# A trunk order with the state-space products sent beside the projections, and state outputs of two groups in one product

### What is the reference?

```python
h = rms_norm(x, norm_mix_g)
u, q, k, v, g_ret, gate_a, gate_b = split(h @ w_in)      # 512, 512, 512, 1024, 1024, 1024, 1024 columns
# S5: 32 groups of 16 channels, 64 complex states each; a linear recurrence over the 512 tokens
s = scan(abar * s_before + bbar @ u_group)
y = Re(C @ s) + d_skip * u
z = gelu(y);  y_s5 = z * sigmoid(z @ w_glu + b_glu)
ret = head_group_norm(retention(rotary(q), rotary(k), v))
merged = sigmoid(gate_a) * (y_s5 @ w_branch_s5) + sigmoid(gate_b) * ((silu(g_ret) * ret) @ w_branch_ret)
x = x + merged @ w_out
x = x + moe_ffn(rms_norm(x, norm_ffn_g))                 # router, top 4 of 32, clamped SwiGLU experts
return rms_norm(x, norm_final_g)
```

### What was edited?

PE's order, the `JOBS` list and the code of the engines that empty the banks change together. The turnings of `u` go between the jobs of `q`; the taps are made for two groups at a time, with a host-made array of zero-padded pairs (`c_pair`, one more input), one pair beside each weight tile of `k2` and `k3`; `xs` follows the first chunk of `v`; the turned heads go beside `g`; `ys`, `yc` and `yd` go beside the eight jobs of `gb`. For `ys` the scanned states are copied into zero-padded pairs, so that one product over 128 rows and 126 columns serves two groups where two products over 64 rows and 63 columns did. The eight small transfers of the taps are issued by SP, the taps' copy into `m0T` is done by ACT, and POOL no longer does either. `z` starts on each quarter of its input as it is ready. The first weight chunk is sent for ahead of the wait for the last part of `x`. In the router, the gate tables (`tg`, `gT` on PE, and their preparation on DVE) are made behind the first two gate-and-up chunks of item 0, and the second expert's first two transfers wait for the first gather.

```diff
 _jobs("u", 4, "A")
+JOBS.extend([("q0", "V"), ("q1", "V")])
 _jobs("ua", BT, "A")
+JOBS.append(("q2", "V"))
 _jobs("ub", 4, "V")
-_jobs("q", HEADS, "V")
-_jobs("k", HEADS, "V")
+JOBS.extend([("q3", "V"), ("k0", "V"), ("k1", "V")])
 _jobs("hT", 8, "A")
-_jobs("kb", 2, "V")
-_jobs("xs", 4, "V")
+JOBS.extend([("k2", "V"), ("k3", "V"), ("kb0", "V")])
 for _h in range(HEADS):
     JOBS.extend([(f"v{2 * _h}", "A"), (f"v{2 * _h + 1}", "A")])
+    if _h == 0:
+        _jobs("xs", 4, "V")
     if _h:
         JOBS.extend((f"in{2 * _h - 2 + j}", "V") for j in range(2))
     JOBS.extend((f"sc{4 * _h + j}", "V") for j in range(4))
 JOBS.extend([("g0", "A"), ("g1", "A"), ("in6", "V"), ("in7", "V")])
-JOBS.extend((f"g{_i}", "A") for _i in range(2, KD))
-_jobs("rT", KD, "V")
+TURNED_BESIDE = {2: 0, 3: 2, 4: 4, 7: 6}
+for _i in range(2, KD):
+    if _i in TURNED_BESIDE:
+        JOBS.extend((f"rT{TURNED_BESIDE[_i] + j}", "V") for j in range(2))
+    JOBS.append((f"g{_i}", "A"))
 _jobs("ga", KD, "A")
-_jobs("ys", 4, "V")
-_jobs("yc", BT, "A")
+JOBS.append(("gb0", "A"))
+for _i in range(4):
+    JOBS.extend([(f"gb{_i + 1}", "A"), (f"ys{_i}", "V")])
+JOBS.extend((f"yc{_i}", "A") for _i in range(4))
+JOBS.append(("gb5", "A"))
+JOBS.extend((f"yc{_i}", "A") for _i in range(4, BT))
+JOBS.append(("gb6", "A"))
 _jobs("yd", 4, "V")
-_jobs("gb", KD, "A")
+JOBS.append(("gb7", "A"))
...
+        pair_r = big[5][:, 0:2048].rearrange("p (g o j) -> p g o j", g=GP, o=2)
+        pair_i = ring[:, 4, :].rearrange("p (g o j) -> p g o j", g=GP, o=2)
...
-            sp.wait_ge(x_in[NT - 1], 16)
             for n in range(N_TRUNK):
                 if n >= len(T_SLOTS):
                     sp.wait_ge(*full(LAST_USE[n - len(T_SLOTS)]))
                 sp.dma_start(ring[:, t_slot(n), :], wt[n]).then_inc(landed[t_slot(n)], 16)
-                if n == 1:
+                if n == 0:
+                    sp.wait_ge(x_in[NT - 1], 16)
+                if n == 2:
                     sp.dma_start(decay, dmask).then_inc(dec_in, 16)
+                if n == C_V + 2:
+                    sp.wait_ge(*emptied("kb0"))
+                    sp.wait_ge(m0_zero, 1)
+                    for r in range(BT):
+                        rows = GRP * (r + 1)
+                        sp.dma_start(m0r[0:rows, r, :], k7[P - rows:P, :]).then_inc(m0_in, 16)
...
+            sp.wait_ge(moved, 16)
...
-            pool.wait_ge(*full("kb1"))
+            pool.wait_ge(*full("ub3"))
+            pool.memset(big[5][:, :], 0.0).then_inc(m0_zero, 1)
+            pool.wait_ge(*full("kb0"))
...
-            pool.wait_ge(*emptied("kb1"))
-            pool.wait_ge(*full("ub3"))
-            pool.memset(big[5][:, :], 0.0).then_inc(m0_zero, 1)
-            pool.wait_ge(m0_zero, 1)
-            for r in range(BT):
-                n = GRP * (r + 1)
-                pool.dma_start(m0r[0:n, r, :], k7[P - n:P, :]).then_inc(m0_in, 16)
-            pool.wait_ge(m0_in, 16 * BT)
-            pool.wait_ge(*full("xs3"))
-            pool.tensor_copy(m0T.rearrange("p g (r c) -> p g r c", r=BT),
-                             m0r.rearrange("p r (g c) -> p g r c", g=NG)).then_inc(m0_ready, 1)
...
+                if c == 0:
+                    act.wait_ge(m0_in, 16 * BT)
+                    act.wait_ge(*full("xs3"))
+                    act.activation(m0T.rearrange("p g (r c) -> p r g c", r=BT),
+                                   m0r.rearrange("p r (g c) -> p r g c", g=NG), ACT.Copy).then_inc(m0_ready, 1)
...
+            act.wait_ge(scan_done, 1)
+            for o in range(2):
+                act.activation(pair_r[:, :, o, :], xr, ACT.Copy, scale=con("half")[:, o:o + 1]).then_inc(pair_ready, 1)
...
+            dve.wait_ge(scan_done, 1)
+            for o in range(2):
+                TS(pair_i[:, :, o, :], xi, con("half")[:, o:o + 1], None, ALU.mult).then_inc(pair_ready, 1)
...
             split_first(2)
+            gates()
             split_first(3)
+            gate_tables()
...
-            for odd in range(2):
-                b = start(f"kb{odd}")
-                p0 = NS * odd
-                for gp in range(GP):
-                    for s, (w, c) in enumerate(((pbr, s5in[:, 2, :]), (pbi, s5in[:, 1, :]))):
-                        last = MM(b[:, gp * GRP:(gp + 1) * GRP],
-                                  w[p0:p0 + NS, gp, :, :].rearrange("p m c -> p (m c)"),
-                                  c[p0:p0 + NS, gp * GRP:(gp + 1) * GRP], start=(s == 0), stop=(s == 1))
-                last.then_inc(bank_full, 1)
-
...
+
+            def taps(m, k):
+
+                b, gp = bk("kb0"), KD * (m - 2) + k
+                for n, w in enumerate((pbr, pbi)):
+                    last = MM(b[:, gp * 2 * GRP:(gp + 1) * 2 * GRP], w[:, gp, :, :].rearrange("p m c -> p (m c)"),
+                              c_pair[:, n, gp * 2 * GRP:(gp + 1) * 2 * GRP], start=(n == 0), stop=(n == 1))
+                if gp == GP - 1:
+                    last.then_inc(bank_full, 1)
+
+            start("kb0")
+            channel_major("k", C_K, hT, KD, None, range(2, 4), taps)
...
+            def heads_by_channel(m, k):
+
+                if m not in TURNED_BESIDE or k not in (1, 4):
+                    return
+                n = TURNED_BESIDE[m] + k // 4
+                pe.wait_ge(*emptied(f"in{2 * (n // 2) + 1}"))
+                b = start(f"rT{n}")
                 for i in range(NT):
-                    last = TR(b[:, i * P:(i + 1) * P], ret[:, i, k * P:(k + 1) * P], ident)
+                    last = TR(b[:, i * P:(i + 1) * P], ret[:, i, n * P:(n + 1) * P], ident)
                 last.then_inc(bank_full, 1)
+
+            channel_major("g", C_G, hT, KD, None, range(2, KD), heads_by_channel)
             channel_major("ga", C_GA, hT, KD, None)
 
+            channel_major("gb", C_GB, hT, KD, None, range(1))
             pe.wait_ge(m0_ready, 1)
             pe.wait_ge(g_ready, 1)
-            pe.wait_ge(scan_done, 1)
...
+            pe.wait_ge(pair_ready, 4)
+
+            def outputs(m, k):
+
+                b, gp = bk(f"ys{m - 1}"), 4 * (m - 1) + k // 2
+                pair = b[:, 2 * NB * (k // 2):2 * NB * (k // 2 + 1)].rearrange("p (o j) -> p o j", o=2)
+                if k % 2 == 0:
+                    for o in range(2):
+                        MM(pair[:, o, :], m0T[:, 2 * gp + o, :], ub[:, 2 * gp + o, :], start=(o == 0), stop=False)
+                    return
+                MM(pair[:, :, 1:NB], gre[:, gp, :, :].rearrange("p m c -> p (m c)"), pair_r[:, gp, :, 0:NB - 1],
+                   start=False, stop=False)
+                last = MM(pair[:, :, 1:NB], gim[:, gp, :, :].rearrange("p m c -> p (m c)"), pair_i[:, gp, :, 0:NB - 1],
+                          start=False, stop=True)
+                if k == KD - 1:
+                    last.then_inc(bank_full, 1)
+
             for i in range(4):
-                b = start(f"ys{i}")
-                for g in range(8):
-                    gg = 2 * (8 * (i // 2) + g) + i % 2
-                    p0, gp, col = NS * (gg % 2), gg // 2, g * NB
-                    MM(b[:, col:col + NB], m0T[:, gg, :], ub[:, gg, :],
-                       start=True, stop=False)
-                    MM(b[:, col + 1:col + NB], gre[p0:p0 + NS, gp, :, :].rearrange("p m c -> p (m c)"),
-                       xr[p0:p0 + NS, gp, 0:NB - 1], start=False, stop=False)
-                    last = MM(b[:, col + 1:col + NB], gim[p0:p0 + NS, gp, :, :].rearrange("p m c -> p (m c)"),
-                              xi[p0:p0 + NS, gp, 0:NB - 1], start=False, stop=True)
-                last.then_inc(bank_full, 1)
-            for i in range(8):
-                if i % 4 == 0:
-                    pe.wait_ge(*emptied(f"ys{i // 2 + 1}"))
+                start(f"ys{i}")
+                channel_major("gb", C_GB, hT, KD, None, range(i + 1, i + 2), outputs)
+
+            def by_block(m, k):
+
+                if k % 2:
+                    return
+                i = 4 * (m - 5) + k // 2
+                pe.wait_ge(*emptied(f"ys{i // 2}"))
                 b = start(f"yc{i}")
                 for g in range(4):
                     last = TR(b[0:NB, g * P:(g + 1) * P], ysb[:, 4 * i + g, :], ident)
                 last.then_inc(bank_full, 1)
-            for c in range(4):
+
+            channel_major("gb", C_GB, hT, KD, None, range(5, 7), by_block)
+
+            def by_channel(m, k):
+
+                if k % 2:
+                    return
+                c = k // 2
                 pe.wait_ge(*emptied(f"yc{2 * c + 1}"))
                 b = start(f"yd{c}")
                 for r in range(BT):
                     last = TR(b[:, r * NB:(r + 1) * NB], yjr[0:NB, r, c * P:(c + 1) * P], ident[0:NB, 0:NB])
                 last.then_inc(bank_full, 1)
-            channel_major("gb", C_GB, hT, KD, None)
-            pe.wait_ge(z_split, 1)
-            channel_major("z", C_GLU, (z_hi, z_lo), 4, None)
+
+            channel_major("gb", C_GB, hT, KD, None, range(7, 8), by_channel)
```

(194 more changed lines are left out.)

38 lines of the change are left out of this document (21 added, 17 removed).

### What does the profiler show before the change?

One profiled execution on the slowest core, in us unless ns is written; L12 is line 12 of the kernel. 1 busy time (PEld: TensorE's weight loads), 2 busy tenths in 40 slices (PEclk: granted clock), 3 DMA queues, 4 the chain that ended last, 5 costly groups with the idle time before them and its releaser, 6 DMA issues.

```text
span 1751.8 us, 23707 instructions
## 1 busy us (share of the span) xinstructions
PE 1675.0 (96%) x8158; PEld 1401.1 (80%) x8158; DVE 1294.4 (74%) x1028; ACT 1028.5 (59%) x831; POOL 447.2 (26%) x411
## 2 busy tenths in 40 slices
PE   6999999999993899999999999999999999999995
PEld 5899878888891688888888888888888888888883
DVE  5532632044526898999899999999899989998995
ACT  4212222052213577777777777777777777777773
POOL 4818996000003012211121112111211121111211
PEclk9979999599996899999999999999999999999997
DMA  5212122023254699999999999999999999999982
GB/s 198 74 47 96 52 72 97 0 88 144 97 203 182 257 363 377 362 376 368 365 377 371 372 371 356 380 372 370 366 369 370 362 373 368 378 372 366 371 322 102
DMA packets 75364, 477.66 MB, mean 273 GB/s; under 512 B 12832, under 2 KB 12960, under 8 KB 21120
## 3 DMA queue, kind: packets, MB, share of 16 engines
q1 hardware_dynamic: 62208, 448.11, 67.0%
q0 software_dynamic: 9808, 17.99, 4.3%
q10 hardware_dynamic: 3312, 11.06, 1.7%
HBM read 470.15 MB, written 23.07 MB: 282 GB/s over the span
## 4 chain that ended last, share of the span: by engine, by line
PE 93%; DVE 2%; DMA 2%; ACT 1%; issue 1%; ACTq 0%; POOL 0%; POOLq 0%; SPq 0%; DVEq 0%
PE bank L1523 20%; PE bank L1524 20%; PE bank L1527 20%; PE bank L1300 15%; PE bank L1317 5%; PE bank L1515 2%; PE bank L1505 2%; PE bank L1511 2%; PE bank L1361 1%; PE bank L1424 1%; PE bank L1422 1%; PE bank L1393 1%; PE bank L1426 1%; PE bank L1382 0%; DMA big<-h_rows,get 0%
## 5 line engine op out<-in xcount | busy, mean ns | idle before, releaser
L1086 DVE TENSOR_TENSOR w_lo<-ring,w_hi 128x2048 fp32r<-128x2048 f32 x384 | 873.0, 2287 | 66.2 <-ACT w_hi L797 57.1
L797 ACT ACTIVATE w_hi<-ring 128x2048 fp32r<-128x2048 f32 x384 | 737.4, 1920 | 258.7 <-PE bank L1527 258.5
L1523 PE MATMUL bank<-w_hi,x_hi 128*128 128x512 f32 x1032 | 403.9, 391 | 0.7 <-DVE x_lo L1201 0.7
L1524 PE MATMUL bank<-w_hi,x_lo 128*128 128x512 f32 x1032 | 403.6, 391 | 0.0
L1527 PE MATMUL bank<-w_lo,x_hi 128*128 128x512 f32 x1032 | 277.0, 390 | 0.0
L1524 PEld LDWEIGHTS bank<-w_hi,x_lo 128*128 128x128 f32 x1032 | 194.5, 188 | 41.6
L1527 PEld LDWEIGHTS bank<-w_lo,x_hi 128*128 128x128 f32 x1032 | 194.4, 188 | 41.1
L1523 PEld LDWEIGHTS bank<-w_hi,x_hi 128*128 128x128 f32 x1032 | 194.7, 189 | 40.0 <-DVE x_lo L1201 1.1
L633 POOL DMA_INDIRECT sums<-big,put x32 | 50.9, 1592 | 667.6 <-ACT big L851 667.6
L1523 PE MATMUL bank<-w_hi,a_hi 128*128 128x512 f32 x512 | 202.1, 395 | 0.0
L1524 PE MATMUL bank<-w_hi,a_lo 128*128 128x512 f32 x512 | 199.4, 389 | 0.0
(11 more groups left out here) (303 smaller groups left out, 2186.0 us busy)
## 6 DMA issues: line engine op xcount, KB each, us to landing
ring<-we SPq DMA_DIRECT2D x389, 1024.0 KB, 7.3
ring<-wt SPq DMA_DIRECT2D x33, 1024.0 KB, 4.8
big<-x ACTq DMA_DIRECT2D x8, 512.0 KB, 6.9
h_rows<-big ACTq DMA_DIRECT2D x4, 512.0 KB, 5.9
sums<-big ACTq DMA_DIRECT2D x4, 512.0 KB, 6.1
big<-sums SPq DMA_DIRECT2D x4, 512.0 KB, 5.5
out<-big SPq DMA_DIRECT2D x4, 512.0 KB, 2.7
big<-dmask SPq DMA_DIRECT2D x1, 1024.0 KB, 9.0
```

The lines of the kernel that those rows point to most:

```text
L797: act.activation(w_hi[hi_slot(s)], ring[:, ring_slot(s), :], ACT.Copy).then_inc(w_rounded, 1)
L1086: TT(w_lo[slot], ring[:, slot, :], w_hi[hi_slot(s)].bitcast(F32), ALU.subtract).then_inc(w_split, 1)
L1523: MM(dst, hi[:, k0 + k, :], w_h[:, k, :], start=(first and k == 0), stop=False)
L1524: MM(dst, lo[:, k0 + k, :], w_h[:, k, :], start=False, stop=False)
```

### What were the times without the change?

| what | value |
|---|---|
| time, median of 3 | 1750.32 us (1749.78 to 1751.78) |
| the profiled execution, its own time | 1753.65 us |
| its span in the profile | 1751.8 us |
| PE busy | 1675.0 us (96%) |
| DVE / ACT / POOL busy | 1294.4 / 1028.5 / 447.2 us |
| granted PE clock, mean | 0.956 |
| chain that ended last, PE's share | 93% |

### Did it help?

New time over old: 0.968, so faster.

| what | before | after |
|---|---|---|
| time, median of 4 | 1750.05 us (1747.38 to 1751.78) | 1693.98 us (1693.02 to 1694.22) |
| span of the profiled execution | 1751.8 us | 1692.4 us |
| granted PE clock, mean | 0.956 | 0.980 |
| PE busy | 1675.0 us | 1618.4 us |

The ratio is 0.968, with a 95% interval of 0.9663 to 0.9697: the change takes 56.1 us off.

What follows compares the result with a forecast made beforehand. The prediction took PE to bound the trunk, at half clock in two stretches. Savings of 61 us on PE's chain less 7 us of losses gave 54 us net, near 1696 us, range 1682 to 1713, chance 0.95 faster.

Steps and rivals of the forecast that it cites:

- the state outputs: `ys` on PE in the trunk: 128 records instead of 192, estimated 20 us where 50.1 us stood, 30 us saved.
- the router: Gate tables leave the first gather's shadow for PE's path: about 5 us lost, with DVE's delayed splits.
- the turning of `u`: Turning `u` between jobs of `q` on PE takes away an idle PE and some slow clock: 5 us saved.
- the turnings of the outputs: The turnings of `ys` on PE, 5.8 us before: about 2.5 us saved.
- Beside projections the clock holds: Taps and outputs on PE, granted 0.50 before, were expected to hold the clock beside full-clock 512-column products.
- The taps: Taps on PE in the trunk: 64 records instead of 128, estimated 6 us instead of 21.68, 15 us saved.
- The way to a slower end that the prediction named: Small products keep `k2`, `k3`, seven `gb` jobs at half clock, 49 us more; router loses 12: 1757 us; slower 0.03.
- The turned heads beside `g`: The turned heads on PE, placed beside the `g` projections: 6 us saved.
- The first chunk sent earlier: The first weight chunk comes earlier at the kernel's start: 1.5 us saved.
- Clock around `xs`: PE clock regained around the block inputs `xs`: 1 us saved.
- No new wait for the scan: POOL's scan should end near 258 us, while PE needs its result near 272 us: no new wait.
- `z` waited: `z` on PE now follows `yd` closely: 2 us lost.

### Why was the prediction right in its sum and wrong on what held the clock for the outputs?

The forecast was 1696 us and the time is 1694.0. The sum held. For its largest term, the state outputs, the prediction had the granted clock and the smaller number of products right, but not what held the clock. That the sum came out so close is in part luck, as several terms missed in ways that cancelled: by the traces the outputs gave 5.4 us and the router 5.9 us more than forecast, the turning of `u` 4.5 us and the turnings of the outputs 1.6 us less.

**The main cause.** The state outputs use two groups' states, zero-padded to 128 rows, in one product of 126 columns. In a stretch of their own these products keep TensorE's clock at 1.00, where the old ones, two of three of them over 64 rows, run it down to 0.50. The outputs, their turnings and `gb` gave 35.1 of the 59.4 us between the two traces; the paired taps come next with 14.3. Place and products of the outputs were varied by themselves in the changed kernel:

| outputs | old products, 64 rows | pairs, 128 rows |
|---|---|---|
| in one stretch | 1730.1 us | 1691.4 us |
| beside the `gb` projections | 1709.4 us | 1694.0 us (the change) |

In the stretch the products took 50.3 us with the old form, 21.6 us with 128 rows but still one group each, and 14.5 us as pairs. So the rows are worth 28.7 us and the second group in the product 7.1 us. At full clock, ahead of the fall, a group of the old form costs 0.95 us, 30 us for 32: so of the 28.7 us an estimated 20 are clock and an estimated 9 are the changes between 128-row and 64-row products. That the clock hangs on the form and not on the columns is shown, for products of 128 rows and 63 columns kept 1.00; whether it hangs on the 64 rows as such or on the changes between 64 and 128 rows is open, since the old products have both and the padded ones neither. The Trainium skill, "TensorE: Matmul & The Clock Gate", section "What's actually happening", has the gate follow how busy the array has been. The trace agrees only if busy is not read as the profile's busy share: PE was 100% busy in the windows with 0.50.

**"Beside projections the clock holds" (the step that failed).** The prediction expected the clock to hold because the outputs stand beside 512-column products. For the old products that would have been right, with 1.00 granted and 20.7 us from 1730.1 to 1709.4 us. For pairs the place is worth nothing: with the pairs in one stretch 1.00 was granted too, and the kernel took 1691.4 us, 2.6 us less than beside `gb`. In that trace `z` starts at 338.3 us against 339.9, and the last turnings take 2.1 us against about 3.4 beside `gb7`.

**The outputs' size.** For the 128 records of the pairs 20 us were estimated, 14.7 measured, so 35.4 instead of 30 us were saved. The estimate started from the old record at half clock, halved; that record held the cost of changing from 128 to 64 rows, which the pairs do not have. The outputs' two turnings saved 0.9 us and not 2.5: 3.7 for `yc` and 3.4 for `yd`, against 5.8 and 2.1.

**The taps.** For the 64 records of the paired taps, one pair beside each weight tile of `k2` and `k3`, 6 us were estimated and 7.4 measured, so 14.3 of the 15 us forecast were saved. Here the place is needed, as the prediction said: with the same paired taps in a stretch behind `k3` the clock fell to 0.50 and the kernel took 1698.2 us. The way to a slower end that the prediction named, `k2`, `k3` and `gb` held at half clock by the small products, did not come: 1.00 was granted in both places.

**Turning `u` between jobs of `q`.** 5 us were forecast, about 0.5 came (16.7 us from the first product of `u` to the end of `xs`, less 14.3 for the taps and 1.9 for `xs`). The old gap had hidden the making of `q`'s first weight chunk. Now `q0` follows `u3` at once, and PE waited 3.2 us and started again at half clock. This is the chain of waits of the kernel after there:

```profile
37.73 0.61 ACT big L722
38.35 0.98 ACT uT L725 x2
39.33 1.81 ACT t_hi L702
...
41.16 2.37 DVE w_lo L958
...
43.57 12.64 PE bank L1364 x48
```

ACT stood 9.2 us before a sine whose angles DVE finished at 37.2 us; behind it in ACT's order are the copies of `u`, then the chunk's high part. A wait was turned into another wait.

**The turned heads beside `g`.** 6 us forecast; 3.4 + 2.7 = 6.1 us measured. The first chunk sent earlier: 1.5 forecast, 1.1 measured. Clock around `xs`: 1 forecast, 1.9 measured.

**No new wait for the scan.** None was forecast; there was a short one. The scan ended at 264.2 us, not 258, and PE needed it at 278.7 us; but DVE made its two copies into pairs behind a chunk's low part and ended them at 279.5 us, so PE stood about 1.0 us for them. `z` waited 0.4 us where 2 were forecast, and from `z` to the end of the trunk 1.2 us were lost.

**The router.** For the gate tables, moved out of the shadow of the first gather to behind item 0's first products, 5 us lost were forecast; 0.9 us were gained in all. With the tables back in the gather's shadow the trace is 1.5 us shorter up to item 0 and the kernel took 1692.6 us, but its runs, 1690.6 to 1694.1, overlap with the change's 1693.0 to 1694.2. The first gather landed in 4.6 us instead of 8.2; that this is due to the second expert's transfers, which now wait for it, was not tried. The changed kernel also sends for that gather later than it need: POOL's copy of the indices took 2.20 us beside DVE's splitting of a chunk, and 0.19 us in the kernel with the tables put back. PE then stood for the gather until 519.79 us, so an estimated 2 us, the difference of the two, could come back by another order on DVE; this was not tried either.

### What carries over to other kernels?

Before moving small products beside big ones to save TensorE's clock, look at their shape: in the stretch of the outputs, where the busy share was 100% and 0.50 was granted, zero rows that brought the products from 64 to 128 partitions gave 33.1 us (1730.1 to 1697.0 us), and a place beside `gb` gave 20.7. The paired taps, 32 columns in a stretch, did need their place between wide products. A stretch of small work that is to be taken away may be hiding the making of the next operand; look at what its producers' queues hold just ahead of it.

### What did the runs show of the hardware?

- Zero-padded rows kept the clock: half of each pair's states are zeros, and 1.00 was granted through 14.5 us of them.
- A PE that never waits can still be granted 0.50: old output products in one stretch, busy 4.00 of 4.00 us in a window at 0.50.
- 64-row products next to 128-row ones cost 0.36 us for the first pair of records against 0.22 us for the second, and the three 512-column products behind a group took 0.22 us more than their pace; behind 64-column products of 128 rows it was 0.07 us.
- Float32 turnings in a row (3.5 + 2.1 us behind the pairs' stretch) kept the clock at 1.00, and they also won it back. In the kernel before, PE did nothing but turnings from 347.10 to 355.06 us, and the clock rose within them:

```profile
344.00:348.00 4.00, 4.00 (x17) 3.39 (x17) 0.69 (x1) 0.00 (x0) 0.00 (x0) 0.50 0.00 0
348.00:352.00 4.00, 4.00 (x23) 3.38 (x21) 0.00 (x0) 2.83 (x5) 0.00 (x0) 0.55 0.00 0
352.00:360.00 8.00, 8.00 (x63) 6.87 (x62) 4.63 (x4) 2.53 (x5) 0.00 (x0) 1.00 0.09 25
```

- POOL's copy of 128x1 elements, 0.19 us by itself, took 2.20 us when it started 0.14 us behind a DVE instruction of 2.29 us, and ended with it (at 514.12 and 514.07 us).
